# Modulation gates of a two-block transformer kernel: kept as rows and spread by DMA through DRAM, in place of diagonals multiplied by ones

## The diff under test

The six gates are no longer turned into columns, scaled into diagonals and multiplied by ones. `job_copy` leaves the job's sums in `job_rows` (rows of 256 on four groups of 32 partitions; inside the loops it copies them a second time into `kept_rows`). GpSimd adds the bias, loaded as rows by four DMAs for each gate (`load_bias`), and `spread` writes the row to a line of DRAM with four DMAs, waits for them, and reads the line back on to all 128 partitions with one DMA. Four jobs (0, 3, 9, 17) now exist as rows only, so their turn and their columns go; job 0 is summed by `job_sums` and no longer by `job_reduce`. The row of gate times bias of stage pw2 is multiplied on GpSimd and spread in the same way. The products for `final` and `last` stay. Some semaphores are merged.

```diff
+GATES = {0: "out", 3: "ffn0", 6: "pw2", 9: "ffn1", 12: "rg_out", 17: "att_out"}
+ROW_ONLY = (0, 3, 9, 17)
+SPREADS = ["out", "ffn0", "pw2", "pw2b", "ffn1", "rg_out", "att_out"]
...
         def _(pool):
...
+            def load_bias(q, src):
+                for g in range(4):
+                    pool.dma_start(row_bias[q][32 * g:32 * g + 32, :],
+                                   src[:, 256 * g:256 * g + 256].broadcast_to([32, 256])).then_inc(sem("row_bias_in"), 16)
+            def gate_rows(q):
+                pool.wait_ge(sem("row_bias_in"), 64 * BIASES_IN[q])
+                if q in (6, 12):
+                    pool.wait_ge(sem("rows_kept"), 5 * (q // 6))
+                    pool.wait_ge(s_cols, cols_upto(q + 2))
+                    src = kept_rows[:, 512:768]
+                else:
+                    pool.wait_ge(s_rows, rows_upto(q))
+                    src = job_rows[:, :]
+                pool.tensor_tensor(job_rows[:, :], src, row_bias[q][:, :], ALU.add).then_inc(sem("gate_rows"), 1)
+            def spread(rows, dst, name):
+                row = gate_dram[name]
+                for g in range(4):
+                    pool.dma_start(row[0:1, 256 * g:256 * g + 256], rows[32 * g:32 * g + 1, :]).then_inc(sem("gate_out"), 16)
+                pool.wait_ge(sem("gate_out"), 4 * gate_landed(name))
+                pool.dma_start(dst[:, :], row[0:1, :].broadcast_to([P, D])).then_inc(sem("gate_in"), 16)
+            def load_gate(q):
+                pool.wait_ge(sem("gate_rows"), SPREADS.index(GATES[q]) + 1)
+                spread(job_rows, gate, GATES[q])
...
+            gate_rows(3)
+            pool.wait_ge(sem("xres"), 4)
+            load_gate(3)
             with pool.Fori(0, 5) as i:
                 load_job(4, ada[1], i * D, range(2, 4), i)
                 load_job(5, ada[1], i * D + D, range(2), i)
+            gate_rows(6)
             load_job(9, ada[1], 5 * D, range(2, 4))
             pow_tiles("n_pw1")
...
+            pool.wait_ge(sem("pw1_u"), 8)
+            load_gate(6)
+            pool.wait_ge(sem("conv_z"), 8)
+            for g in range(4):
+                pool.dma_start(pw2b_rows[32 * g:32 * g + 32, :],
+                               t_in["od_pw2_b"][0:1, 256 * g:256 * g + 256].broadcast_to([32, 256])).then_inc(sem("row_bias_in"), 16)
             pow_half("ln", NT)
-
-            pool.wait_ge(*seen("gate", "pw2b", 2))
+            pool.wait_ge(sem("row_bias_in"), 64 * 4)
+            pool.tensor_tensor(pw2b_rows[:, :], pw2b_rows[:, :], job_rows[:, :], ALU.mult).then_inc(sem("gate_rows"), 1)
+            pool.wait_ge(*seen("full", "ln", KT))
+            pool.wait_ge(sem("gate_rows"), 4)
+            pool.wait_ge(sem("gate_in"), gate_landed("pw2"))
+            spread(pw2b_rows, bias_gate, "pw2b")
+
+            load_bias(9, ada_b[1:2, 5 * D:6 * D])
+            load_bias(12, mod_b[0:1, 2 * D:3 * D])
+            load_bias(17, mod_b[1:2, 2 * D:3 * D])
+            pool.wait_ge(sem("gate_in"), gate_landed("pw2b"))
             for n in range(2 * NT):
                 t, cols = n // 2, slice(512 * (n % 2), 512 * (n % 2) + 512)
                 pool.tensor_tensor(x[:, t, cols], x[:, t, cols], bias_gate[:, cols], ALU.add).then_inc(sem("x_bias"), 1)
...
@@ job_copy (ScalarE)
-                if q > 3:
-                    act.wait_ge(s_red, at(q - 3, i, 1))
+                if q >= 4:
+                    act.wait_ge(s_cols, at(cols_upto(q - 1), i, 1))
+                    done = GATES[max(p for p in GATES if p < q and (i is None or p != q))]
+                    act.wait_ge(sem("gate_in"), gate_landed(done))
+                elif q == 3:
+                    act.wait_ge(sem("gate_in"), gate_landed("out"))
+                if i is not None:
+                    act.activation(kept_rows[:, bass.ds(i * 256, 256)], COLS[:, 256:512], ACT.Copy).then_inc(sem("rows_kept"), 1)
                 act.activation(job_rows[:, :], COLS[:, 256:512], ACT.Copy).then_inc(s_rows, 1)
...
@@ dense_out and ffn (ScalarE)
-                gate_copy(stage)
-                if stage == "pw2":
-                    gate_copy("pw2b", bias_gate, 6)
...
-                gate_copy(f"ffn{layer}", b=0)
...
@@ the residual sums, ffn, pw2, rg_out, att_out (VectorE)
-                dve.wait_ge(*seen("gate", stage, 2))
+                dve.wait_ge(sem("gate_in"), gate_landed(stage))
...
-                job_cols(first_job - 1)
-                dve.wait_ge(s_cols, first_job)
-                gate_diag(f"ffn{layer}", mc(6 * layer + 5))
...
-            gate_diag("pw2", mc(8))
-            link(dve.tensor_tensor(b_col[:, :], mc(8), pc("od_pw2_b", 0, KT), ALU.mult))
-            bg = bias_gate[:, :].rearrange("p (k f) -> p k f", k=KT)
-            dve.tensor_tensor(bg, ident[:, :].unsqueeze(1).broadcast_to([P, KT, P]),
-                              b_col[:, :].unsqueeze(2).broadcast_to([P, KT, P]), ALU.mult).then_inc(sem("diag"), 1)
...
-            gate_diag("rg_out", mc(V_MOD0 + 2))
...
-            gate_diag("att_out", mc(V_MOD1 + 2))
...
@@ gate_mid and ffn (TensorE)
-                    gate_mm(stage)
                     if stage == "out":
                         pe.wait_ge(sem("four_lo"), 2)
-                    if stage == "pw2":
-                        gate_mm("pw2b", bias_gate, 6)
...
-                gate_mm(f"ffn{layer}", b=0)
                 down(FCH - 1, base + 3 * FCH - 1, None, True)
```

More of the change, by code:

```diff
@@ L59, with gate_landed, rows_upto, cols_upto @@
 JOBS = list(range(2, 20))
+GATES = {0: "out", 3: "ffn0", 6: "pw2", 9: "ffn1", 12: "rg_out", 17: "att_out"}
+ROW_ONLY = (0, 3, 9, 17)
+SPREADS = ["out", "ffn0", "pw2", "pw2b", "ffn1", "rg_out", "att_out"]
+BIASES_IN = {0: 1, 3: 3, 6: 3, 9: 7, 12: 7, 17: 7}
+def gate_landed(name):
+    return 16 * SPREADS.index(name) + 16
+def rows_upto(q):
+    return sum(p not in (1, 2) for p in range(q + 1))
+def cols_upto(q):
+    return sum(p not in ROW_ONLY for p in range(q + 1))
+def turned_upto(q):
+    return sum(p not in ROW_ONLY and p > 2 for p in range(q + 1))
 STAGES = [("in", 10), ("out", 4), ("ffn0", 3 * FCH), ("pw1", 8), ("pw2", 4), ("ffn1", 3 * FCH),
@@ L95 @@
 GATED = {"diag": 1, "gmm": 1, "gate": 2}
-PRODUCT = {**GATED, "part": 2}
+PRODUCT = {"part": 2}
 STEPS = [("n_x", WHOLE), ("n_ctx", WHOLE),
          ("sub", {"ss": 12, "ms": 1, "rstd": 1, "xn": NT, "tr": 2 * HEADS, "full": HEADS, "hi": HEADS, "lo": HEADS}),
-         ("out", PRODUCT), ("n_ffn0", TILED), ("ffn0", {**GATED, "part": 3}), ("n_pw1", TILED),
+         ("out", PRODUCT), ("n_ffn0", TILED), ("ffn0", {"part": 3}), ("n_pw1", TILED),
          ("ln", {"ms": 1, "rstd": 1, **SPLIT}), ("pw2", PRODUCT),
-         ("pw2b", GATED), ("n_ffn1", TILED), ("ffn1", {**GATED, "part": 3}), ("n_final", RESCALED), ("final", GATED),
+         ("n_ffn1", TILED), ("ffn1", {"part": 3}), ("n_final", RESCALED), ("final", GATED),
          ("n_rg", {**TILED, "ss": NT}), ("rg", SPLIT), ("rg_out", PRODUCT), ("n_kv", TILED), ("n_att", {"tr": 2 * KT, **SPLIT}),
@@ L207, in build @@
         sp_c = small("sp_c", [P, 8, KT])
+        kept_rows = place("kept_rows", [P, 5 * 256], BIG + 17 * KB)
+        row_bias = {0: place("row_bias0", [P, 256], S1 + 7 * KB), 3: place("row_bias3", [P, 256], BIG + 22 * KB),
+                    6: place("row_bias6", [P, 256], BIG + 23 * KB), 9: place("row_bias9", [P, 256], BIG + 22 * KB),
+                    12: place("row_bias12", [P, 256], BIG + 23 * KB), 17: place("row_bias17", [P, 256], FOUR_G + 1024)}
+        pw2b_rows = place("pw2b_rows", [P, 256], BIG + 17 * KB)
         prow = place("prow", [P, 3, P], 112 * KB)
@@ L287, in build @@
         sq_half = place("sq_half", [P, 2, 512], BIG + 13 * KB)
+        gate_dram = {name: nc.dram_tensor(f"gate_{name}", (1, D), F32, kind="Internal").ap()
+                     for name in (*GATES.values(), "pw2b")}
         bank = [ctx.enter_context(nc.psum_tensor(f"bank{i}", [P, 512], F32)) for i in range(8)]
@@ L413, in _ @@
         def _(pool):
[L414 to L418, removed]
+            pool.memset(silu_pad[:, :, :], 0.0).then_inc(sem("filled"), 1)
+            pool.memset(ones[:, :], 1.0).then_inc(sem("filled"), 1)
+            pool.memset(neg_half[:, :], -0.5).then_inc(sem("filled"), 1)
+            pool.memset(four_w[:, :, :], 0.0).then_inc(sem("filled"), 1)
+            pool.wait_ge(sem("filled"), 3)
             def pow_half(stage, n):
@@ L438, in load_job @@
                                    kview(w)[:, 2 * j:2 * j + 2, bass.ds(col, D)]).then_inc(a_landed[j % 2], 16)
+            def load_bias(q, src):
[21 more added lines that the diff above has]
+                spread(job_rows, gate, GATES[q])
+            ada_b, mod_b = t_in["ada_b"], t_in["mod_b_2"]
             ada = [t_in["ada_w"][n] for n in range(2)]
@@ L453, in _ @@
             pool.dma_start(mask[:, :], t_in["k_mask"]).then_inc(sem("mask_in"), 16)
+            pool.wait_ge(sem("turn"), 12)
+            load_bias(0, ada_b[0:1, 2 * D:3 * D])
+            gate_rows(0)
```

(97 more changed lines are left out.)

## The computation

```python
def first_block(...):                       # DEPTH = 2
    for i in range(DEPTH):
        mod_l = jnp.split((silu_c @ ada_w[i] + ada_b[i])[:, None, :], 6, axis=-1)
        h_l = modulate(rmsnorm(x, mix_norm_g[i]), mod_l[0], mod_l[1])
        # i = 0: attention and Fourier mixer "out";  i = 1: convolution "pw1", "pw2"
        y_l = mixer(h_l)
        x = x + mod_l[2] * y_l
        x = x + mod_l[5] * swiglu(modulate(rmsnorm(x, ffn_norm_g[i]), mod_l[3], mod_l[4]),
                                  ffn_w1[i], ffn_w3[i], ffn_w2[i])
    return rmsnorm(x, final_g)

def conformer_conv(h, ...):
    ...
    u = jax.nn.silu(layernorm(u, ln_g, ln_b))
    return u @ pw2_w + pw2_b

def second_block(x, c, mod_w, mod_b, ...):  # an RG-LRU mixer "rg", then attention "att"
    cs = jax.nn.silu(c)
    for layer in range(DEPTH):
        shift, scale, gate = jnp.split(cs @ mod_w[layer] + mod_b[layer], 3, axis=-1)
        h = _modulate(_rmsnorm(x, norm_g[layer]), shift, scale)
        ...
        x = x + gate[:, None, :] * y
    return _rmsnorm(x, final_norm_g)
```

## Baseline

| what | value |
|---|---|
| device time, median of 3 | 1071.15 us (1065.59 to 1072.08) |
| time of the profiled execution | 1070.5 us |
| its span in the trace | 1068.7 us |
| granted TensorE clock, mean | 0.951 of full |
| TensorE busy | 950.9 us, 89% |
| VectorE busy | 751.5 us, 70% |
| ScalarE busy | 469.9 us, 44% |
| GpSimd busy | 96.6 us, 9% |
| chain that ended last | PE 71%, DVE 15%, ACT 5%, issue 4%, DMA 2%, POOL 1% |

### Profiler output for the unedited kernel

One profiled execution on the slowest core, in us unless ns is written; L12 is line 12 of the kernel. 1 busy time (PEld: TensorE's weight loads), 2 busy tenths in 40 slices (PEclk: granted clock), 3 DMA queues, 4 the chain that ended last, 5 costly groups with the idle time before them and its releaser, 6 DMA issues.

```text
span 1068.7 us, 12457 instructions
## 1 busy us (share of the span) xinstructions
PE 950.9 (89%) x4385; PEld 744.1 (70%) x4385; DVE 751.5 (70%) x1061; ACT 469.9 (44%) x728; POOL 96.6 (9%) x134
## 2 busy tenths in 40 slices
PE   3799986989999999899887999999958968998986
PEld 1588664766888888676566788888747856776765
DVE  0697497688768777865388877677779397784464
ACT  1542356444343343443254443443455764544461
POOL 0000010113001000100030001010000400100000
PEclk8799998898999999899988999999989989999998
DMA  9977164267998889545025698998825353764001
GB/s 355 375 258 255 40 224 147 82 228 253 343 323 286 310 292 303 189 145 155 3 80 197 232 344 290 309 295 297 313 79 197 110 191 133 261 250 158 1 1 40
DMA packets 115814, 222.91 MB, mean 209 GB/s; under 512 B 7146, under 2 KB 63180, under 8 KB 115770
## 3 DMA queue, kind: packets, MB, share of 16 engines
q1 hardware_dynamic: 92608, 141.57, 38.3%
q0 software_dynamic: 20992, 80.13, 22.0%
q10 hardware_dynamic: 2170, 0.64, 0.3%
HBM read 221.27 MB, written 1.05 MB: 208 GB/s over the span
## 4 chain that ended last, share of the span: by engine, by line
PE 71%; DVE 15%; ACT 5%; issue 4%; DMA 2%; POOL 1%; ACTq 0%; POOLq 0%; DVEq 0%; SPq 0%
PE bank L1668 20%; PE bank L1670 19%; PE bank L1669 19%; DVE w_lo L1016 4%; ACT w_hi L533 2%; DMA w_land<-ev_w_in_dram 2%; DVE job_sum L1033 1%; PE bank L2195 1%; PE bank L1725 1%; DVE tmp L1103 1%; DVE x L1104 1%; PE bank L1894 1%; PE bank L2029 1%; POOL x L489 1%; DVE xfull L1142 1%
## 5 line engine op out<-in xcount | busy, mean ns | idle before, releaser
L1668 PE MATMUL bank<-w_hi,xT_hi 128*128 128x512 f32 x816 | 337.9, 414 | 31.6 <-DVE xT_lo L1126 14.1
L1016 DVE TENSOR_TENSOR w_lo<-w_land,w_hi 128x2048 fp32r<-128x2048 f32 x124 | 283.4, 2289 | 99.0 <-ACT w_hi L533 98.7
L1669 PE MATMUL bank<-w_lo,xT_hi 128*128 128x512 f32 x816 | 326.8, 401 | 0.0
L1670 PE MATMUL bank<-w_hi,xT_lo 128*128 128x512 f32 x816 | 326.4, 400 | 0.0
L533 ACT ACTIVATE w_hi<-w_land 128x2048 fp32r<-128x2048 f32 x124 | 236.9, 1912 | 135.2 <-PE bank L1670 132.0
L1668 PEld LDWEIGHTS bank<-w_hi,xT_hi 128*128 128x128 f32 x816 | 159.1, 195 | 72.6 <-issue 27.5
L1670 PEld LDWEIGHTS bank<-w_hi,xT_lo 128*128 128x128 f32 x816 | 158.7, 194 | 35.1
L1669 PEld LDWEIGHTS bank<-w_lo,xT_hi 128*128 128x128 f32 x816 | 159.4, 195 | 32.2 <-issue 1.0
L1033 DVE SCALAR_TENSOR_TENSOR job_sum<-a_land,silu_c,job_sum 128x1024 f32<-128x1024 f32 x126 | 164.2, 1303 | 6.6 <-DMA a_land<-mod_w_dram 3.1
L1668 PE MATMUL bank<-w_hi,hT_hi 128*128 128x512 f32 x176 | 70.4, 400 | 1.0 <-DVE w_lo L1016 1.0
L1670 PE MATMUL bank<-w_hi,hT_lo 128*128 128x512 f32 x176 | 68.7, 390 | 0.0
(11 more groups left out here) (291 smaller groups left out, 1051.3 us busy)
## 6 DMA issues: line engine op xcount, KB each, us to landing
w_land<-ffn_w_dram SPq DMA_DIRECT2D x132, 512.0 KB, 5.6
a_land<-ada_w_dram POOLq DMA_DIRECT2D x40, 1024.0 KB, 5.8
a_land<-mod_w_dram POOLq DMA_DIRECT2D x24, 1024.0 KB, 6.0
w_land<-od_pw_w_dram SPq DMA_DIRECT2D x24, 512.0 KB, 5.3
w_land<-ev_w_in_dram SPq DMA_DIRECT2D x20, 512.0 KB, 11.7
w_land<-ada_w_dram SPq DMA_DIRECT2D x16, 512.0 KB, 11.0
a_land<-kv_mod_w_dram POOLq DMA_DIRECT2D x8, 1024.0 KB, 6.6
w_land<-rg_w_in_dram SPq DMA_DIRECT2D x16, 512.0 KB, 6.2
```

Source lines behind the costliest of these rows:

```text
L1016: dve.tensor_tensor(w_lo[u % N_SPLIT][:, :], w_land[n % N_LAND][:, :], w_hi[u % N_SPLIT][:, :].bitcast(F32), ALU.subtract).then_inc(s_lo, 1)
L1668: pe.matmul(dst, hi, whi, start=start, stop=False)
L1669: pe.matmul(dst, hi, wlo, start=False, stop=False)
L1670: return pe.matmul(dst, lo, whi, start=False, stop=stop)
```

## On the chip

Run time went up by 0.91%.

The kernel after took 1078.74 us (median of 10 runs, 1076.21 to 1082.45), the kernel before 1068.56 us (10 runs, 1065.59 to 1074.82): a ratio of 1.0091, 95% interval 1.0072 to 1.0110. It is slower by 0.9%, some 10 us, where 1065 us was forecast.

What follows compares the result with a forecast made beforehand. TensorE, busy for 89% of the span, was taken to bound the kernel where the change acts. 1071.15 - 6.9 (ones products) - 1 (head of ffn1) + 1.5 (pw2) gave about 1065 us, range 1057 to 1075.

Steps and rivals of the forecast that it cites:

- 7.9 us of gains: 6.9 us from ones products removed in ffn0, ffn1, rg_out and att_out, plus 1 us at the head of ffn1.
- That rows can be spread everywhere outside pw2 while TensorE works: Outside pw2, rows spread while TensorE works on the stage's products, and the DMA engines have room; no loss counted.
- The forecast's way to the slow side: Small DRAM transfers over 10 us each: pw2 additions 15 us late, job matrices late, about 1083 us; over 1% slower: 0.11.
- 1.72 us back at each of four stages: Ones products removed at ffn0, ffn1, rg_out and att_out give back 1.72 us each, 6.9 us in all.
- The loss in pw2, 1.5 us: In pw2 GpSimd's additions of the gated bias start 1 to 2 us later; 1.5 us counted as lost.
- the forecast's path: In pw2 the row's DRAM round trip and twelve bias loads delay GpSimd's additions, which ended last, to about 552 us.
- The 1 us for the head of ffn1: Diagonals on VectorE and copies on ScalarE go; 1 us gained at ffn1's head, where VectorE is last ready.

## Looking back

### Why the prediction was wrong: GpSimd's queue was priced in one stage only

**The main cause** of the slower kernel (1078.74 us against 1068.56, ratio 1.0091) is the order of GpSimd's instructions. The change put bias loads, waits for their landing and the spreading of rows in front of the power of the attention norm and of a job's matrix load at the head of the first feed-forward stage. With only these two brought forward again, and all else of the change kept, the kernel took 1063.18 us, a ratio of 0.9946 to the kernel before: the change itself is a gain, and the order took 15.6 us from it by the medians, 12.2 us by the spans of the two traces.

That this kernel's 1063.18 us lies near the forecast of 1065 us is luck. The forecast counted 7.9 us of gains, at the ends of four stages and at the head of ffn1; in this kernel's trace 3.1 us of them came, in rg_out and att_out, and another 3.5 us in kv and att_in, where it had none.

**That rows can be spread everywhere outside pw2 while TensorE works** was the step that failed. The forecast asked whether a row comes in time for its residual sum, and it does. It did not ask what stands behind the row's instructions on the same engine. Nor did the DMA engines have room everywhere, as it said: in the kernel before they were busy for 0.99 of the stretch from 255 to 285 us, at the head of ffn0. The attention norm's mean squares were taken at 190.12 us and their power began at 196.74 us; TensorE stood idle for 6.64 us and its granted clock over 196 to 208 us was 0.58 of full, where the kernel before had 0.99 over the same work (195 to 206 us). With the power alone taken first, the idle time was 0.35 us. At the head of ffn0 the second half of a matrix was issued at 269.98 us in place of 259.30 us, and VectorE waited 9.51 us for it; with that load alone taken first the wait was 2.72 us and the kernel took 1071.88 us. In the traces the two steps cost 6.4 and 5.7 us.

**The forecast's way to the slow side** named GpSimd held in its waits and matrices issued late, but made it hang on writes and reads that take over 10 us each. Its 1083 us was not worked out either: additions 15 us late in place of the 1.5 us make 1078.3 us, and the rest stood for late matrices without a price. No write or read of a row took 10 us in the kernel after: the first gate's four writes of 1 KB kept GpSimd waiting for 1.3 us and the broadcast landed in 3.7 us. By the Trainium skill's page "DMA: Bandwidth & Descriptors", section "Anatomy of one DMA — SWDGE (gpsimd) path", a load of 512 KB from GpSimd's queue takes about 2.0 us plus its bytes at 436 GB/s, an estimate of 3.2 us. The 3.7 us of this quiet stretch are near it; beside the matrices of ffn0 the same broadcast took 6.0 us. With every row's broadcast doubled, 3.7 MB more, the kernel with both brought forward took 1063.45 us, 0.27 us more by the medians. Short instructions in the wrong place were enough.

**1.72 us back at each of four stages**: right in two. Across rg_out and att_out the kernel after makes up 1.6 and 1.4 us of its lag. At the ends of ffn0 and ffn1 nothing came back, though the products of ones were on the chain there. TensorE before, and TensorE after, at the end of ffn0:

```profile
427.14 0.38 PE L1763 MATMUL bank<-ident,job_rows 128*128 128x128 f32 x2
427.36 1.88 PE L1725 MATMUL bank<-gate,ones 128*128 128x512 f32 x4
```

```profile
436.94 0.38 PE L1848 MATMUL bank<-ident,job_rows 128*128 128x128 f32 x2
438.80 0.47 PE L1756 MATMUL bank<-w_hi,hT_hi 128*128 128x512 f32 x1 [1.48 <-DVE hT_lo L1458]
```

The last down product must wait for the hidden operand's low part from VectorE. The ones product filled that wait; without it TensorE idles for 1.48 us, and that product starts 1.86 us behind the turn of the job's rows where it started 1.67 us behind it before. A chain shows the work that ended last, not what would end last without it. So two of the four terms, 3.4 us, were false.

**The loss in pw2, 1.5 us**: it came to 2.65 us (2.1 us with both brought forward), and in the kernel after not by the forecast's path. As forecast, the additions of the gated bias began late, behind the twelve bias loads:

```profile
559.39 3.92 POOL L475 DMA_DIRECT2D row_bias<-mod_b_dram  x8
563.33 5.04 POOL L579 TENSOR_TENSOR x<-x,bias_gate 128x512 f32<-128x512 f32 x4
```

But they ended at 568.37 us, and the residual sum began only at 572.08 us. It stood behind four job sums of VectorE's own, 10.90 us long where the kernel before had 7.98 us for them; one of them took 6.89 us beside the additions. With both brought forward, the residual sum did wait for the additions, 2.48 us, as forecast:

```profile
559.77 0.69 DVE L1207 TENSOR_TENSOR tmp<-bank,gate 128x512 f32<-128x512 f32 x1 [2.48 <-POOL x L581]
```

**The 1 us for the head of ffn1** did not come: TensorE's first product there is 12.13 us late, the loop of ffn1 13.78 us. GpSimd's queue is not the reason. The matrix load behind the spreading of the row, issued at 611.54 us where the kernel before had 599.13 us, had waited 3.18 us for a job sum of VectorE, and was no later than the work around it. The lag grows in TensorE's clock: from its first product to the products of the job's sums it took 5.66 us before, 7.25 us after and 7.29 us with both brought forward. The same stretch before and then after (window, length, busy time and count of PE, PEld, DVE, ACT and POOL, granted clock, DMA share, GB/s):

```profile
582.00:590.00 8.00, 6.80 (x37) 5.09 (x38) 4.56 (x17) 4.03 (x12) 0.00 (x0) 1.00 0.40 131
```

```profile
594.00:602.00 8.00, 7.36 (x28) 5.67 (x32) 3.95 (x15) 2.44 (x9) 0.00 (x0) 0.79 0.45 133
```

Why the clock was lower there was not settled.

**What was not forecast and helped.** The kernel after is already 2.55 us early at the end of the attention, for which no cause was looked for. It makes up 1.7 us in kv and 2.0 us from there to att_in. In kv it lacks a stretch at the lower clock (before, then after, the same columns):

```profile
899.00:913.00 14.00, 10.74 (x46) 8.32 (x44) 9.62 (x22) 7.55 (x13) 0.00 (x0) 0.88 0.22 75
```

```profile
911.00:924.00 13.00, 9.71 (x49) 7.64 (x48) 10.22 (x23) 7.71 (x15) 0.14 (x1) 1.00 0.24 81
```

With the norm's power alone taken first the clock over 900 to 915 us was 0.89 again, and only 0.1 us was made up in kv. Why the clock stayed up in the kernel after was not settled. In att_in the gain is the change's own. The attention's first scores had to wait for the column of job 17, which VectorE took behind a weight's low part; job 17 is now a row only, and the scores start at once. VectorE and TensorE before, then TensorE after:

```profile
982.56 2.29 DVE L1016 TENSOR_TENSOR w_lo<-w_land,w_hi 128x2048 fp32r<-128x2048 f32 x1 [6.21 <-ACT w_hi L533]
984.77 0.16 DVE L1050 TENSOR_TENSOR mcol<-bank,pcol 128x8 f32<-128x8 f32 x1
985.03 0.46 PE L2270 MATMUL bank<-akT,aqT 128*128 128x128 f32 x2 [2.19 <-issue]
```

```profile
993.06 0.38 PE L2352 MATMUL bank<-akT,aqT 128*128 128x128 f32 x2
```

Not settled either is 1.4 us at the very end: VectorE's last instruction is 7.25 us late, the span 8.6 us. In every variant of the changed kernel 1.3 to 1.7 us more stand behind that instruction than in the kernel before.

### What to carry to other kernels

Before work is moved to an idle engine, read that engine's list in order: for each item moved in, name what stands behind it and when that is needed. An engine that is busy for 9% of the span, as GpSimd was before, can still be the one whose next instruction everybody waits for, and loads that feed a tight pipeline are issued first, waits on a round trip last. And before a product on the chain is counted as a gain, look at what the instruction behind it waits for: only the difference comes back.

### What the runs showed of the hardware that was not expected

GpSimd and VectorE stretch each other, and the price falls on either. In the kernel before, GpSimd's four additions of 128x512 took 8.74 us beside VectorE's job sums, four of which took 7.98 us. After, the same four additions took 5.04 us, and one job sum, 1.28 us by itself, took 6.89 us (the chain of waits of the kernel after):

```profile
561.27 1.29 DVE job_sum L1135
562.58 6.89 DVE job_sum L1135
569.56 1.29 DVE job_sum L1135
```

The Trainium skill's page "SBUF — State Buffer", section "SBUF: two separate sides", says that the two engines share a port pair under an exclusive lock held for a whole instruction, which the one that starts first gets; for a VectorE instruction without a fast mode it says so of one with two inputs in SBUF against a GpSimd one that reads SBUF, which is the case here. That the two hold each other up agrees with these rows. But the job sum recorded from 562.58 us ended at 569.47 us, behind four additions that began only at 563.33 us and ended at 568.37 us. That does not fit the part on who starts first, and the measurement decides.

Writes of 1 KB from GpSimd's queue landed in about 1.5 us where the queue was empty, and behind two loads of 1 MB they held GpSimd for 8.91 us.
